# First mixer: gelu as one ScalarE function, bias on VectorE, one panel rounded by GpSimd; three small moves in the second and fourth mixer

## The chip, the cores and the metric

The kernel is one program on one core of a Trainium2 chip. The metric is the device time of one execution in microseconds (us). The core's engines run side by side, each through its own instruction queue in order: TensorE (PE; its weight loads are listed as PEld), VectorE (DVE), ScalarE (ACT), GpSimd (POOL) and SyncE (SP, which issues DMAs here). They wait for one another by semaphores: an instruction raises a counter when it is done, and a waiting engine stands still, with all that is queued behind, until the counter is high enough.

## What is computed

A decoder trunk of four layers on a residual stream of 512 positions by 1024 features, in float32. Each layer is a token mixer followed by a gated feed-forward part (FFN) with 2816 hidden features. The mixers are, in this order, a Griffin block with the RG-LRU recurrence, a Mamba-2 state space mixer, sliding window attention, and HGRN2. The first is what the change is mostly about:

```python
def _rg_lru_mixer(h, w_in, conv_w, conv_b, w_gate, b_gate, lam, w_out):
    proj = h @ w_in
    gate_branch, xr = proj[..., :D_RNN], proj[..., D_RNN:]
    xc = _causal_dwconv(xr, conv_w, conv_b)                 # 4 taps
    xb = xc.reshape(bsz, s, LRU_BLOCKS, LRU_BLK)            # 10 blocks of 128
    gates = jnp.einsum('bsnc,nce->bsne', xb, w_gate) + b_gate
    r, i = sigmoid(first half of gates), sigmoid(second half)
    log_a = -LRU_C * r * jax.nn.softplus(-lam)
    a = jnp.exp(log_a)
    u = jnp.sqrt(-jnp.expm1(2.0 * log_a)) * (i * xc)
    _, hs = lax.associative_scan(_linear_combine, (a, u), axis=1)
    y = jax.nn.gelu(gate_branch) * hs
    return y @ w_out
```

The second mixer convolves, applies silu and exponentials of running sums, and normalises; the fourth takes tanh and silu gates, builds a chunked linear recurrence and normalises each of 8 heads by the mean of the squares of its output.

## The kernel before

**Tiling.** Activations are held transposed, features on the 128 partitions and 512 positions along the row. A matrix product is worked tile by tile: one output tile of 128 features fills one PSUM bank (512 float32). For precision each weight and each activation is split in two, a rounded "big" part (float32r) and a bfloat16 "rest", so an input tile is 8 matmuls of big parts (line 307) and 8 of rests (line 317); output tiles are the same at lines 349 and 353.

**The panels.** The weights come from DRAM in panels, one per tile, in a ring of four slots. For panel n SP issues the DMA (line 248) when the split of panel n-4 is done; ScalarE writes the big part (line 259, `round_until`, called by `round_ahead`), which needs the slot's old panel used by TensorE (`panel_used`); GpSimd subtracts it from the panel to get the rest (line 278, four pieces), which raises `panel_split`. The places at which `round_ahead` stands in ScalarE's queue are written out by hand.

**The first mixer.** Ten blocks j = 0 to 9, each with two tiles: `raw_tile(j)` = 2j (the branch that is convolved) and `gate_tile(j)` = 2j+1 (the gelu branch). TensorE's order (`lru_tensor`) is: tile raw(j), the two gate products of block j-1 (`gates`, lines 909 and 911, plain float32), tile gate(j); after gate(9) the first part of output tile 0, gates(9), then output tiles 1 to 3 and last the `lru_tail` products (line 366), which need the last two blocks. Banks 0 to 3 rotate over the tiles, banks 5 and 6 hold the gate products, banks 4, 7 and (for j = 9) 5 the block's result y.

VectorE's iteration j (`lru_vector`), in order: `raw(j)` (tile times 1/rms, line 1018), `rest(j-4)` (1084), `tap(j,0)`, `rooted(j-3)` (1062), `tap(j,1)`, `driven(j-3)` (1069), `tap(j,2)` (all taps line 1029), `scan(j-3)` (1074), `gated(j-1)` (1055), `inner(j-1)` (1043), `joined(j-3)` (1080), `gate(j)` (1037), `gelu(j-1)` (1048). After the loop comes a tail for blocks 6 to 9, written out.

ScalarE's iteration j (`lru_scalar`): `bias(j)` (943: the last tap and the bias of the convolution), round a panel, `gates(j-1)` (962, 964: two Tanh), `decay(j-1)` (973 Exp, 974 Tanh), round a panel, `gelu(j-1)` (955, a Tanh), `high(j-3)` (983), `square(j)` (949), and for even j `root(j-2)` (979: one Sqrt over a pair of blocks). So gelu is built of a square, a product, a Tanh and a product. Exp and Tanh lie in one function table and Sqrt in another, hence a table load before each Sqrt and before the next Tanh (ACT_TABLE_LOAD rows of lines 979 and 962). The tail after the loop is gates(9), decay(9), gelu(9), root(8), high(7), the rounding of panel 24 (`round_ahead(..., "lru_out", 0)`), high(8), high(9), the rounding of panel 25.

**The second mixer.** `ssd_scalar` replays a list of events made by `ssd_events`. At positions 10, 20, 30 and 40 (`SSD_TURN`) a group's head work begins; the first Exp of a head (`seg`, line 1539) needs the Exp table, the Silu of the tiles (1520) needs another, and the loads stand where the function is first needed. `spread` (1532) follows, and TensorE's `out` (1397) waits for it.

**The fourth mixer.** VectorE's queue begins with eight small operations, waits for 1/rms, clears two buffers (lines 2058 and 2059), waits for a mask and then takes the first tile (2071). For each head h, tail step 3 squares the output twice (line 2013: float32 and rounded), VectorE subtracts (2143), and step 4 averages over the partitions with two float32r matmuls (1941, 1943).

Of the kernel before, what the change touches and what calls it, by code (L numbers as in the profile page):

```python
# [129 lines left out]
def release(g):  # L130

    if g >= 2 * LRU_T:
        return g
    j = g // 2
    return min(g + 1, 2 * LRU_T - 1) if g % 2 else max(g - 1, 0)


class Core:
# [80 lines left out]
    def free(self, job, i):  # L219

        g = self.tile0[job] + i
        return g + 1 if g < 4 else 4 + release(g - 4) + 1

    def evicted(self, job, i):

        return 4 + release(self.tile0[job] + i) + 1
# [262 lines left out]
def part_squares(dve, k, c):  # L489
# [3 lines left out]
    dve.wait_ge(k.s("sq_parted"), c + (HG_H if c == 2 * DEPTH - 1 else 0))  # L493
# [119 lines left out]
def norm_in_parts(pe, k, l):  # L613

    parted = 2 * l + (HG_H if l == DEPTH - 1 else 0)
# [209 lines left out]
GELU_A = float(np.sqrt(2.0 / np.pi))  # L825
GELU_B = GELU_A * 0.044715
# [46 lines left out]
def lru_tensor(pe, k):  # L873
# [27 lines left out]
    def gates(j):  # L901
# [3 lines left out]
        if j:  # L905
            pe.wait_ge(k.s("lru_decay"), 2 * j)
            pe.wait_ge(k.s("lru_gated"), j)
# [29 lines left out]
def lru_scalar(act, k):  # L937
# [3 lines left out]
    def bias(j):  # L941
        act.wait_ge(k.s("lru_raw"), j + 1)
        act.activation(k.ps[:, k.bank(job, raw_tile(j)), :], b.raw[:, j % 2, 3:], ACT.Identity,
                       bias=k.p("lru_conv_b", j), scale=k.p("lru_conv_w", j + 3 * LRU_T)
                       ).then_inc(k.s("lru_biased"), 1)

    def square(j):
        act.wait_ge(k.s("lru_gate"), j + 1)
        act.activation(k.ps[:, k.bank(job, gate_tile(j)), :], b.gate[:, j % 4, :], ACT.Square,
                       scale=float(np.sqrt(GELU_B))).then_inc(k.s("lru_gate_sq"), 1)  # L950

    def gelu(j):
        act.wait_ge(k.s("lru_inner"), j + 1)
        inner = k.ps[:, k.bank(job, gate_tile(j)), :]
        act.activation(inner, inner, ACT.Tanh).then_inc(k.s("lru_gate_tanh"), 1)

    def gates(j):
# [4 lines left out]
        act.activation(r, r, ACT.Tanh, bias=b.half_bias[:, bass.ds(j, 1)], scale=0.5).then_inc(k.s("lru_gates_read"), 1)  # L962
# [4 lines left out]
    def decay(j):  # L967
        r, u = k.ps[:, 5, :], j % 4
        rate, quarter = b.half_rate[:, bass.ds(j, 1)], b.quarter_rate[:, bass.ds(j, 1)]
        act.wait_ge(k.s("lru_gates_read"), 2 * j + 1)  # L970
        if j >= 4:
            act.wait_ge(k.s("lru_y"), lru_step(j - 4, SCANNED))
# [12 lines left out]
    for j in range(LRU_T):  # L985
# [6 lines left out]
        if j:  # L992
            gelu(j - 1)
# [1846 lines left out]
```

## Time and profile before

| what | value |
|---|---|
| time, median of 3 runs | 1744.08 us (1743.40 to 1744.37) |
| time of the profiled execution | 1743.81 us, its span in the trace 1741.9 us |
| PE busy | 1708.2 us, 98% of the span |
| DVE, ACT, POOL busy | 1151.8, 1104.5 and 1229.3 us |
| first mixer, until the last products of its input and tail | about 0 to 149 us of the span |

A profile page comes from one execution. "Busy" is the union of an engine's instruction times. In a timeline row stand the start and the length in us, engine, line and operation, what it writes and reads, the number of merged instructions (x), and in brackets how long the engine was idle before it and who released it. Start-to-start distances are a little less than the lengths, as the ends of neighbouring instructions overlap: 0.60 us where a VectorE row says 0.68.

### The profile page before, as it was taken

Reading aid. Unit: us, or ns where it says so; the run is one execution under the profiler, and the core shown is the slowest. Engines: PE = TensorE matmul, PEld = TensorE weight load, DVE = VectorE, ACT = ScalarE, POOL = GpSimd, SP = SyncE. Lnnn points to the kernel's source line nnn. Section 1 sums busy time; section 2 is a strip of 40 time slices with the busy share of each in tenths; the row PEclk is TensorE's granted clock in tenths of the full one; section 3 lists DMA queues with packets and bytes.
Section 4 is the critical chain, followed back from the end, with each engine's and each line's share of the span. In section 5 each row is a group of like instructions: output and inputs, shape, how many; then the busy total and the mean of one; then the engine's idle time right before and its main releaser. Section 6 shows DMA issues by size and latency. Waiting matters only on the chain.

```text
span 1741.9 us, 27143 instructions
## 1 busy us (share of the span) xinstructions
PE 1708.2 (98%) x9708; PEld 1030.1 (59%) x9708; DVE 1151.8 (66%) x1977; ACT 1104.5 (63%) x1584; POOL 1229.3 (71%) x1772
## 2 busy tenths in 40 slices
PE   7989999999999999999999999999999999999999
PEld 3546666655555556666665666666656665566665
DVE  6886777328888864777418968776248886677720
ACT  7877666456877846666545776665455665866632
POOL 6856777877456647877877667778866554777785
PEclk9999999999999999999999999999999999999999
DMA  7323444446233315444444114444443332344453
GB/s 263 120 80 127 153 150 143 154 151 182 68 96 100 107 61 168 157 145 146 144 158 135 50 57 144 146 150 153 150 128 98 98 98 74 123 155 145 146 156 122
DMA packets 65614, 226.53 MB, mean 130 GB/s; under 512 B 8149, under 2 KB 9045, under 8 KB 65109
## 3 DMA queue, kind: packets, MB, share of 16 engines
q1 hardware_dynamic: 64236, 221.89, 40.0%
q10 hardware_dynamic: 1245, 2.92, 0.6%
q8 instruction: 78, 1.28, 0.3%
q14 instruction: 55, 0.45, 0.1%
HBM read 222.48 MB, written 2.10 MB: 129 GB/s over the span
## 4 chain that ended last, share of the span: by engine, by line
PE 81%; DVE 8%; ACT 6%; issue 4%; POOL 1%; DMA 0%; SPq 0%; DVEq 0%; ACTq 0%; POOLq 0%
PE psum L307 25%; PE psum L317 24%; PE psum L349 13%; PE psum L353 12%; DVE psum L1660 1%; ACT w_big L259 1%; PE psum L2328 1%; PE psum L2364 1%; ACT psum L1504 1%; PE psum L1888 1%; ACT L1539 1%; ACT psum L1539 1%; PE psum L1933 1%; DVE arena L1705 1%; PE psum L2345 0%
## 5 line engine op out<-in xcount | busy, mean ns | idle before, releaser
L278 POOL TENSOR_TENSOR w_rest<-w_panel,w_big 128x256 bf16<-128x256 f32 x1660 | 1169.3, 741 | 435.2 <-ACT w_big L259 434.6
L307 PE MATMUL psum<-x_big,w_big 128*128 128x512 f32 x2248 | 651.1, 423 | 9.0 <-ACT x_big L399 6.9
L317 PE MATMUL psum<-x_rest,w_rest 128*128 128x512 bf16 x2248 | 556.1, 382 | 1.9 <-DVE x_rest L502 1.9
L259 ACT ACTIVATE w_big<-w_panel 128x1024 fp32r<-128x1024 f32 (+1 forms) x415 | 418.4, 1032 | 171.3 <-PE psum L353 100.0
L307 PEld LDWEIGHTS psum<-x_big,w_big 128*128 128x128 f32 x2248 | 415.4, 189 | 130.0 <-issue 21.6
L317 PEld LDWEIGHTS psum<-x_rest,w_rest 128*128 128x128 bf16 x2248 | 188.2, 98 | 281.6 <-issue 100.1
L735 DVE SCALAR_TENSOR_TENSOR psum<-ffn_raw,params,psum 128x512 f32<-128x512 f32 x352 | 264.4, 751 | 7.2 <-ACT psum L689 1.0
L727 DVE TENSOR_TENSOR ffn_raw<-psum,rstd 128x512 f32<-128x512 f32 x176 | 121.2, 691 | 128.9 <-PE psum L317 119.8
L689 ACT ACTIVATE psum<-ffn_raw,params 128x512 f32<-128x512 f32 x176 | 137.4, 782 | 101.5 <-DVE ffn_raw L727 101.1
L349 PE MATMUL psum<-g_big,w_big 128*128 128x512 f32 x704 | 199.6, 423 | 0.0
L569 DVE SCALAR_TENSOR_TENSOR x_resid<-psum,x_resid 128x512 f32<-128x512 f32 x64 | 43.8, 688 | 224.2 <-PE psum L353 216.2
L353 PE MATMUL psum<-g_rest,w_rest 128*128 128x512 bf16 x704 | 170.0, 381 | 0.0
L349 PEld LDWEIGHTS psum<-g_big,w_big 128*128 128x128 f32 x704 | 132.8, 189 | 36.4
L696 ACT ACTIVATE g_big<-psum 128x512 fp32r<-128x512 f32 x88 | 52.5, 597 | 109.8 <-DVE psum L744 109.7
L353 PEld LDWEIGHTS psum<-g_rest,w_rest 128*128 128x128 bf16 x704 | 61.2, 98 | 88.0 <-issue 26.8
L349 PE MATMUL psum<-y_big,w_big 128*128 128x512 f32 x320 | 106.9, 456 | 1.0 <-ACT w_big L259 0.5
L502 DVE SCALAR_TENSOR_TENSOR x_rest<-x_big,psum 128x512 bf16<-128x512 f32 x64 | 43.9, 686 | 90.9 <-ACT psum L403 90.8
L353 PE MATMUL psum<-y_rest,w_rest 128*128 128x512 bf16 x320 | 90.1, 383 | 0.8 <-POOL w_rest L278 0.8
L349 PEld LDWEIGHTS psum<-y_big,w_big 128*128 128x128 f32 x320 | 60.1, 191 | 16.3 <-issue 3.9
L399 ACT ACTIVATE x_big<-x_resid,shifted_gain 128x512 fp32r<-128x512 f32 x64 | 45.5, 711 | 32.7 <-DVE x_resid L569 31.5
L744 DVE TENSOR_TENSOR psum<-psum,ffn_silu_out 128x512 f32<-128x512 f32 x88 | 61.5, 699 | 7.0 <-ACT ffn_silu_out L712 4.1
L748 DVE SCALAR_TENSOR_TENSOR g_rest<-g_big,psum 128x512 bf16<-128x512 f32 x88 | 59.9, 680 | 2.7 <-ACT g_big L696 2.7
(276 smaller groups left out, 1666.1 us busy)
## 6 DMA issues: line engine op xcount, KB each, us to landing
w_panel<-in_up SPq DMA_DIRECT2D x176, 512.0 KB, 3.5
w_panel<-in_dn SPq DMA_DIRECT2D x64, 448.0 KB, 3.2
w_panel<-in_ssd_in SPq DMA_DIRECT2D x41, 512.0 KB, 3.5
w_panel<-in_dn SPq DMA_DIRECT2D x32, 512.0 KB, 3.5
w_panel<-in_hgrn_in SPq DMA_DIRECT2D x32, 512.0 KB, 3.5
w_panel<-in_lru_in SPq DMA_DIRECT2D x18, 512.0 KB, 3.5
w_panel<-in_ssd_out SPq DMA_DIRECT2D x16, 512.0 KB, 3.4
w_panel<-in_swa_in SPq DMA_DIRECT2D x12, 512.0 KB, 3.5
```

Of the source, the lines that this page charges most:

```text
L259: act.activation(k.w1[:, slot, 0:words], k.w[:, slot, 0:words], ACT.Copy, scale=(SHIFT - 1) / SHIFT).then_inc(k.s("panel_big"), 1)
L278: rest = pool.tensor_tensor(k.w2[:, slot, a], k.w[:, slot, a], k.w1[:, slot, a].bitcast(F32), ALU.subtract)
L307: pe.matmul(out, k.w1[:, slot, q * m:(q + 1) * m], k.x1[:, q, :], start=q == 0, stop=False)
L317: mm = pe.matmul(out, k.w2[:, slot, q * m:(q + 1) * m], k.x2[:, q, :], start=False, stop=q == DT - 1)
L349: pe.matmul(out, k.w1[:, slot, (q - p0) * P:(q - p0 + 1) * P], y1[:, q, :], start=q == 0, stop=False)
L353: mm = pe.matmul(out, k.w2[:, slot, (q - p0) * P:(q - p0 + 1) * P], y2[:, q, :], start=False, stop=q == kt - 1)
L689: act.activation(out, k.ffn_raw[:, j % 2, half, 2:], ACT.Identity, bias=k.p("ffn_conv_b", j + (l * 2 * FF_T + half * FF_T)), scale=k.p("ff ...
L696: act.activation(k.g1[:, j, :], k.ps[:, lin_bank(j), :], ACT.Copy, scale=1 / SHIFT).then_inc(k.s("ffn_hi"), 1)
L727: dve.tensor_tensor(k.ffn_raw[:, j % 2, half, 2:], k.ps[:, k.bank(job, i), :], k.rstd[:, :], ALU.mult).then_inc(k.s("banks_free"), 1)
L735: dve.scalar_tensor_tensor(out, k.ffn_raw[:, j % 2, half, tap:tap + S], k.p("ffn_conv_w", j + ((l * 3 + tap) * 2 * FF_T + half * FF_T)), o ...
L744: dve.tensor_tensor(out, out, k.ffn_silu[:, j % 2, :], ALU.mult).then_inc(k.s("ffn_gated"), 1)
L748: dve.scalar_tensor_tensor(k.g2[:, j, :], k.g1[:, j, :].bitcast(F32), 1 - SHIFT, k.ps[:, lin_bank(j), :], ALU.mult, ALU.add).then_inc(k.s( ...
```

## The change

- **First mixer, ScalarE.** `bias`, `square` and the Tanh of gelu go. Instead `gelu(j)` is one activation by the function Gelu_apprx_tanh, in place in the SBUF buffer `b.gate`; both of a pair are done right behind the pair's Sqrt. The r gate's Tanh now writes the SBUF buffer `b.root` instead of leaving its result in PSUM bank 5; Exp and the second Tanh of `decay` read it there, and the second Tanh, in place, waits for Exp. So the next block's gate product waits for the two gate Tanh and no longer for `decay`.
- **First mixer, VectorE.** `bias(j)` is a tensor_scalar (SBUF to PSUM) right behind `raw(j)`. `inner` and `gelu` go; `gate(j)` itself frees the bank. `joined` is a plain product. The tail has another order, and blocks 8 and 9 are worked as (a+1)*wu in SBUF (`grown`) and then times the root (`scaled`).
- **First mixer, panels.** Panel 23 is rounded by GpSimd (four tensor_scalar pieces) ahead of its split; ScalarE skips it, and rounds panel 24 after high(8) and high(9), not before. The out-of-order bank release (`release`) goes.
- **Second mixer.** ScalarE loads the Exp table by hand ahead of the bias activation that precedes the first Exp of a group (three places).
- **Fourth mixer.** The two clearings and the wait for the masks move from before the first tile to behind the second. For the last two heads the squares are averaged by one plain float32 matmul, without the rounded square and the subtraction.

```diff
+POOL_ROUNDS = 2 * LRU_T - 1 + RING
 def weights_gpsimd(pool, k, n, between=None):
     slot, words = n % RING, PANELS[n][2]
+    if n == POOL_ROUNDS:
+        pool.wait_ge(k.s("panel_used"), n - RING + 1)
+        pool.wait_ge(k.s(f"panel_landed{slot}"), 16 * (n // RING + 1))
+        pool.wait_ge(k.s("panel_big"), k.rounds(n) - 1)
+        for at in range(0, words, PIECE):
+            a = slice(at, min(at + PIECE, words))
+            big = pool.tensor_scalar(k.w1[:, slot, a], k.w[:, slot, a], (SHIFT - 1) / SHIFT, 1.0, ALU.mult, ALU.mult)
+        big.then_inc(k.s("panel_big"), 1)
...
 lru_tensor, gates(j):
-            pe.wait_ge(k.s("lru_decay"), 2 * j)
+            pe.wait_ge(k.s("lru_gates_read"), 2 * j)
...
 lru_scalar:
-    def bias(j): ...
-    def square(j): ...
     def gelu(j):
-        act.wait_ge(k.s("lru_inner"), j + 1)
-        inner = k.ps[:, k.bank(job, gate_tile(j)), :]
-        act.activation(inner, inner, ACT.Tanh).then_inc(k.s("lru_gate_tanh"), 1)
+        act.wait_ge(k.s("banks_free"), k.evicted(job, gate_tile(j)))
+        gate = b.gate[:, j % 4, :]
+        act.activation(gate, gate, ACT.Gelu_apprx_tanh).then_inc(k.s("lru_gelu"), 1)
     def gates(j):
-        act.activation(r, r, ACT.Tanh, bias=..., scale=0.5).then_inc(k.s("lru_gates_read"), 1)
+        if j >= 4:
+            act.wait_ge(k.s("lru_y"), lru_step(j - 4, SCANNED))
+        act.activation(b.root[:, j % 4, :], r, ACT.Tanh, bias=..., scale=0.5).then_inc(k.s("lru_gates_read"), 1)
     def decay(j):
-        r, u = k.ps[:, 5, :], j % 4
+        r, a = b.root[:, j % 4, :], b.a[:, j % 4, :]
-        act.activation(b.a[:, u, :], r, ACT.Exp, bias=rate, scale=rate).then_inc(k.s("lru_decay"), 1)
-        act.activation(b.root[:, u, :], r, ACT.Tanh, bias=quarter, scale=quarter).then_inc(k.s("lru_decay"), 1)
+        act.activation(a, r, ACT.Exp, bias=rate, scale=rate).then_inc(k.s("lru_decay"), 1)
+        act.wait_ge(k.s("lru_decay"), 2 * j + 1)
+        act.activation(r, r, ACT.Tanh, bias=quarter, scale=quarter).then_inc(k.s("lru_decay"), 1)
     for j in range(LRU_T):
-        bias(j)
         round_ahead(act, k, job, raw_tile(j))
         if j:
             gates(j - 1)
             decay(j - 1)
-        round_ahead(act, k, job, gate_tile(j))
-        if j:
-            gelu(j - 1)
+        if j < LRU_T - 1:
+            round_ahead(act, k, job, gate_tile(j))
         if j >= 3:
             high(j - 3)
-        square(j)
         if j >= 2 and j % 2 == 0:
             root(j - 2)
+            gelu(j - 2)
+            gelu(j - 1)
     gates(LRU_T - 1)
     decay(LRU_T - 1)
-    gelu(LRU_T - 1)
     root(LRU_T - 2)
     high(LRU_T - 3)
-    round_ahead(act, k, "lru_out", 0)
+    gelu(LRU_T - 2)
+    gelu(LRU_T - 1)
     for j in range(LRU_T - 2, LRU_T):
         high(j)
+    k.rounded += 1
+    act.wait_ge(k.s("panel_split"), k.split(job, gate_tile(LRU_T - 1) + RING))
     round_ahead(act, k, "lru_out", 1)
...
 lru_vector:
+    def bias(j):
+        dve.wait_ge(k.s("lru_raw"), j + 1)
+        dve.tensor_scalar(k.ps[:, k.bank(job, raw_tile(j)), :], b.raw[:, j % 2, 3:], k.p("lru_conv_w", j + 3 * LRU_T),
+                          k.p("lru_conv_b", j), ALU.mult, ALU.add).then_inc(k.s("lru_tapped"), 1)
-    def inner(j): ...
-    def gelu(j): ...
+    def grown(j):
+        wu = b.wu[:, j % 4, :]
+        dve.scalar_tensor_tensor(wu, b.a[:, j % 4, :], 1.0, wu, ALU.add, ALU.mult).then_inc(k.s("lru_y"), 1)
+    def scaled(j):
+        dve.tensor_tensor(lru_y(k, j), b.wu[:, j % 4, :], b.root[:, j % 4, :], ALU.mult).then_inc(k.s("lru_y"), 1)
     for j in range(LRU_T):
         raw(j)
+        bias(j)
...
             gated(j - 1)
-            inner(j - 1)
         if old:
             joined(j - 3)
         gate(j)
-        if mid:
-            gelu(j - 1)
-    rest(six); inner(nine); rooted(seven); gated(nine); driven(seven); gelu(nine); scan(seven); joined(seven)
-    rooted(eight); rooted(nine); driven(eight); driven(nine); rest(seven); scan(eight); scan(nine)
+    rooted(seven); driven(seven); rest(six); scan(seven); gated(nine); joined(seven)
+    grown(eight); grown(nine); scaled(eight); scaled(nine); scan(eight); rest(seven); scan(nine)
     joined(eight); joined(nine); rest(eight); rest(nine)
...
 ssd_scalar, evict(n):
+            if n - 1 in SSD_TURN:
+                act.preload_act_table_set(LOG_EXP)
             act.wait_ge(k.s("ssd_raw"), n + 1)
...
+HG_PARTED = HG_H - 2
 hgrn_tensor, tail(h, 4):
+        elif t == 4 and h >= HG_PARTED:
+            pe.wait_ge(k.s("hgrn_sq"), HG_PARTED + h + 1)
+            pe.matmul(k.ps[:, 4, :], k.c("mean"), k.sq[:, h % 2, :], start=True, stop=True
+                      ).then_inc(k.s("hgrn_sum"), 1)
 hgrn_vector:
     norm_vector(dve, k, 6)
-    chain(dve.memset(b.attn, 0.0))
-    chain(dve.memset(b.near, 0.0))
-    dve.wait_ge(k.s("mixer_landed"), 112)
...
         elif i == 3:
             dve.scalar_tensor_tensor(q, raw, ...)
+            if h == 0:
+                chain(dve.memset(b.near, 0.0))
+                chain(dve.memset(b.attn, 0.0))
+                dve.wait_ge(k.s("mixer_landed"), 112)
```

(The diff is cut: tail calls are joined on one line, and unchanged arguments are shortened.)

## Rows read from the trace of the kernel before

**Rows 1.** The page, its first part: busy us, share, count.
```profile
PE 1708.2 (98%) x9708; PEld 1030.1 (59%) x9708; DVE 1151.8 (66%) x1977; ACT 1104.5 (63%) x1584; POOL 1229.3 (71%) x1772
```

**Rows 2.** Timeline of PE, 0 to 175 us: start, length, line, shape, [idle before, releaser].
```profile
35.48 1.10 PE L909 MATMUL psum<-arena 128*128 128x512 f32 x2 [0.65 <-ACT arena L974]
...
53.80 1.02 PE L909 MATMUL psum<-arena 128*128 128x512 f32 x2
...
62.71 1.02 PE L909 MATMUL psum<-arena 128*128 128x512 f32 x2
...
72.28 1.10 PE L909 MATMUL psum<-arena 128*128 128x512 f32 x2 [0.52 <-DVE arena L1055]
...
111.24 1.10 PE L909 MATMUL psum<-arena 128*128 128x512 f32 x2 [1.51 <-DVE arena L1055]
...
127.22 0.73 PE L366 MATMUL psum<-y_big 128*128 128x512 f32 x2 [1.57 <-DVE y_rest L1084]
```

**Rows 3.** Timeline of DVE, 60 to 130 us.
```profile
62.16 0.68 DVE L1080 SCALAR_TENSOR_TENSOR psum<-arena,psum 128x512 f32<-128x512 f32 x1
...
67.14 0.76 DVE L1029 SCALAR_TENSOR_TENSOR psum<-arena,params,psum 128x512 f32<-128x512 f32 x1 [1.92 <-ACT psum L943]
...
71.46 0.67 DVE L1055 SCALAR_TENSOR_TENSOR arena<-psum,arena 128x512 f32<-128x512 f32 x1
...
81.83 0.68 DVE L1080 SCALAR_TENSOR_TENSOR psum<-arena,psum 128x512 f32<-128x512 f32 x1
```

**Rows 4.** Timeline of ACT, 60 to 135 us.
```profile
64.09 1.28 ACT L979 ACT_TABLE_LOAD   x1
65.38 1.06 ACT L979 ACTIVATE arena<-arena 128x1024 f32<-128x1024 f32 x1
66.35 0.77 ACT L943 ACTIVATE psum<-arena,params 128x512 f32<-128x512 f32 x1
...
68.11 1.28 ACT L962 ACT_TABLE_LOAD   x1
69.40 0.66 ACT L962 ACTIVATE psum<-psum,arena 128x512 f32<-128x512 f32 x1
...
124.31 1.06 ACT L259 ACTIVATE w_big<-w_panel 128x1024 fp32r<-128x1024 f32 x1 [4.56 <-PE psum L353]
```

**Rows 5.** Groups of instructions by line and form, whole span: busy us, mean ns.
```profile
L943 ACT ACTIVATE psum<-arena,params 128x512 f32<-128x512 f32 x10 | 7.8, 775 | 4.2 <-DVE arena L1018 4.2
L1967 ACT ACTIVATE arena<-arena 128x512 f32<-128x512 f32 x8 | 5.1, 632 | 28.0 <-DVE arena L2071 28.0
L1734 DVE COPY x_sqsum<-x_sq 128x512 f32<-128x512 f32 x1 | 0.4, 415 | 0.0
L2458 DVE TENSOR_SCALAR arena<-arena,params 128x512 f32<-128x512 f32 x2 | 2.0, 984 | 0.0
L376 POOL TENSOR_SCALAR y_big<-arena 128x256 fp32r<-128x256 f32 x8 | 3.2, 404 | 0.7
```

**Rows 6.** Timelines of ACT and PE, 434 to 452 us, second mixer.
```profile
443.11 0.78 ACT L1504 ACTIVATE psum<-arena,params 128x512 f32<-128x512 f32 x1 [4.06 <-DVE arena L1648]
446.73 0.94 PE L1397 MATMUL psum<-arena 128*128 128x128 f32 x6 [0.49 <-ACT arena L1532]
```

**Rows 7.** Timelines of DVE and PE, 1272 to 1312 us, start of the fourth mixer.
```profile
1291.21 0.91 DVE L2058 MEMSET arena<- 128x1024 f32 x1 [0.28 <-DVE arena L2056]
1292.55 0.69 DVE L2071 TENSOR_TENSOR arena<-psum,rstd 128x512 f32<-128x512 f32 x1
1287.86 1.08 PE L609 MATMUL psum<-x_sqsum,consts 128*128 128x512 f32 x2
1296.30 0.65 PE L1877 MATMUL psum<-arena 128*32 128x64 f32 x32 [1.10 <-DVE arena L2077]
```

**Rows 8.** Timeline of PE, 1440 to 1510 us, end of the fourth mixer.
```profile
1477.15 0.50 PE L1941 MATMUL psum<-x_sq_high,mean_big 128*128 128x512 f32 x1 [1.18 <-ACT x_sq_high L2013]
1477.87 0.50 PE L1943 MATMUL psum<-x_sq_parts,mean_big 128*128 128x512 f32 x1 [0.22 <-DVE x_sq_parts L2143]
```

More of the change, by code:

```diff
@@ L127 @@
 POOL_SQUARES = range(1, 6)
[L130 to L135, printed above, removed]
 class Core:
@@ L961, in gates @@
         act.wait_ge(k.s("lru_r_done"), j + 1)
-        act.activation(r, r, ACT.Tanh, bias=b.half_bias[:, bass.ds(j, 1)], scale=0.5).then_inc(k.s("lru_gates_read"), 1)
+        if j >= 4:
+            act.wait_ge(k.s("lru_y"), lru_step(j - 4, SCANNED))
+        act.activation(b.root[:, j % 4, :], r, ACT.Tanh, bias=b.half_bias[:, bass.ds(j, 1)], scale=0.5
+                       ).then_inc(k.s("lru_gates_read"), 1)
         act.wait_ge(k.s("lru_i_done"), j + 1)
@@ L1037, in gate @@
         dve.tensor_tensor(b.gate[:, j % 4, :], k.ps[:, k.bank(job, gate_tile(j)), :], k.rstd[:, :], ALU.mult
-                          ).then_inc(k.s("lru_gate"), 1)
-    def inner(j):
-        dve.wait_ge(k.s("lru_gate_sq"), j + 1)
-        bank = k.ps[:, k.bank(job, gate_tile(j)), :]
-        dve.scalar_tensor_tensor(bank, bank, GELU_A, b.gate[:, j % 4, :], ALU.add, ALU.mult
-                                 ).then_inc(k.s("lru_inner"), 1)
-    def gelu(j):
-        dve.wait_ge(k.s("lru_gate_tanh"), j + 1)
-        dve.scalar_tensor_tensor(b.gate[:, j % 4, :], k.ps[:, k.bank(job, gate_tile(j)), :], 1.0, b.gate[:, j % 4, :],
-                                 ALU.add, ALU.mult).then_inc(k.s("banks_free"), 1)
+                          ).then_inc(k.s("banks_free"), 1)
     def gated(j):
@@ L1107, in lru_vector @@
         gate(j)
-        if mid:
-            gelu(j - 1)
     six, seven, eight, nine = range(LRU_T - 4, LRU_T)
+    rooted(seven)
+    driven(seven)
     rest(six)
-    inner(nine)
-    rooted(seven)
+    scan(seven)
     gated(nine)
-    driven(seven)
-    gelu(nine)
-    scan(seven)
     joined(seven)
-    rooted(eight)
-    rooted(nine)
-    driven(eight)
-    driven(nine)
+    grown(eight)
+    grown(nine)
+    scaled(eight)
+    scaled(nine)
+    scan(eight)
     rest(seven)
-    scan(eight)
     scan(nine)
@@ L2011, in tail @@
                 act.wait_ge(k.s("hgrn_sum"), h)
-            for out in (k.sq[:, h % 2, :], k.sq_high[:, :]):
+            for out in (k.sq[:, h % 2, :], k.sq_high[:, :])[:2 if h < HG_PARTED else 1]:
                 act.activation(out, k.ps[:, 7, :], ACT.Square, scale=mean_scale(P)).then_inc(k.s("hgrn_sq"), 1)
@@ L2140, in tail @@
                                          ).then_inc(k.s("hgrn_state"), 1)
-        elif t == 3:
+        elif t == 3 and h < HG_PARTED:
             dve.wait_ge(k.s("hgrn_sq"), 2 * h + 2)
```

38 lines of the change are left out of this document (14 added, 24 removed).

## The prediction

> **What bounds the kernel.** First the page: PE is busy 98% of the span [rows 1], so a change can win only the 34 us in which PE stands still, and only by taking a wait of PE away; what it saves on ACT or DVE is worth nothing elsewhere. Then PE's timeline, to place those waits. In the first mixer the gate products of blocks 3 and 4 start 8.90 us apart (53.80, 62.71), with no wait between: that is PE's own pace for two tiles and a gate pair. From there to block 9 they start 9.7 us apart (five intervals from 62.71 to 111.24), and two waits of 1.5 us stand at the end, for `gated(8)` at 111.24 and for `rest(9)` at 127.22 [rows 2]. If PE never waited from block 0 on, its path would be: gates(1) at 34.43 (35.48 less 1.05 that it lost against a tight tile of 5.08), gates(2) to (8) each 8.90 later, at 96.73, gates(9) 8.0 later at 104.7 (one tile and the first 12 output matmuls), and the last products 13.8 after it, at 118.5 instead of 127.22. So the first mixer holds 8.7 us at most.
>
> Why does PE wait there? DVE's timeline shows it: in every odd iteration DVE stands 1.92 us at its first tap for ACT's `bias` [rows 3], because ACT does high, square, a table load, Sqrt and only then bias [rows 4]. DVE and ACT chase each other: `joined` ends at 62.84 and two iterations later at 82.51, 19.67 us for two blocks against PE's 17.8. That loop is the bound from block 5 on.
>
> **The change, first mixer.** I follow the loop with new contents. T is the end of `joined` in an even iteration, G the start of `gated` in the next.
>
> *From T to G, on ACT.* Before: 62.84 to 71.46, 8.6 us. Now: high 0.62; load 1.29 (64.09 to 65.38); Sqrt 0.97 (65.38 to 66.35) plus 0.1, because a load waits until its forerunner has ended; a load 1.29 for gelu; two gelu; a rounding 1.06; a load 1.29 back (68.11 to 69.40); Tanh r 0.59 and Tanh i 0.65 [rows 4]. The trace has no Gelu. Its price: a Tanh of the same size, SBUF to SBUF and in place, is 0.63 [rows 5], 0.54 start to start; from below none of it can be less than 0.5, from above I allow the 0.78 of an activation with pointers [rows 5]. I take 0.54 each. Sum 9.0 us. The rows show Exp and Tanh sharing a table, and cannot show whether gelu's table also holds Tanh. If it does, the load back moves behind the two Tanh: G comes 1.3 earlier and `high` and with it `rest` 1.3 later in the second half, so the loop keeps its length to 0.1 us; only PE's last gate product comes earlier.
>
> A table switch costs 1.29 us here, from the start of a load to the start of what follows it, and at most 0.1 us before it [rows 4]. The Trainium skill, "ScalarE: Activation LUTs", section "What ACT_TABLE_LOAD costs", says 1283 ns for the load and about 1380 ns for a drain, 2.66 us for every switch. The load agrees with the trace; the drain does not show in it. By that page the three switches would make T to G 13.1 us; that is a rival below.
>
> *From G to the next T, on DVE.* Before: 71.46 to 82.51, 11.05 us [rows 3]. In it stood `inner` twice and `gelu` once, 0.60 each, and a wait of 0.34 for bias: less 2.1. New: one `bias`. The nearest rows to its price are far apart: a copy of this size 0.42, a tensor_scalar with pointers from SBUF to SBUF 0.98 [rows 5], the taps with a pointer 0.66 start to start. I take 0.67 as the result goes to PSUM like the taps'. Sum 9.6 us (9.3 to 9.9). In this stretch `rest` needs ACT's high, which comes 2.95 after G (Exp, now a completed wait, Tanh, a rounding, high), and DVE reaches it at 3.06: just covered; every further 0.1 on ACT is paid here.
>
> The Trainium skill, "VectorE: DVE Perf Modes", section "Mode 2×_2P — use both read ports for one tensor", gives single-source float32 operations two elements a cycle if both sides are SBUF. `bias` writes PSUM, so by that rule it stays at the slow rate; the copy row at 0.42 has SBUF on both sides and agrees.
>
> *The walk.* Two blocks now take 9.0 + 9.6 = 18.6 us instead of 19.67, still over PE's 17.8. Until block 4 PE leads: gates(3) at 52.23, so raw(4) starts on DVE at 52.25, and eleven operations later (7.45: nine of about 0.62, a scan of 1.13, the last 0.68) T = 59.7. Two rounds: 96.9. Then G = 105.9, the `gated(8)` for which PE's gates(9) wait, until 106.6: here PE stands about 1.9 us. *Tail* from G: gates(9) on PE to G+2.7, its Tanh to 3.3, Exp, wait and Tanh to 4.7, load and Sqrt to 7.0; then DVE: two `scaled` 1.2, scan 1.13, rest 0.6, scan 1.2, two `joined` 1.3, ACT's high 0.7, rest(9) 0.7, with hand-overs G+14.1 = 120.0 (before 16.8 from 110.42). The gelu pair lies beside scaled and scan. High(8) no longer stands behind the rounding of panel 24, which waited 4.56 us for PE [rows 4]. PE without waits would be there at 106.6+13.8 = 120.4 by its own work, so the last products start at about 120.2, 7.0 us earlier than 127.22. If gelu's table holds Tanh, gates(9) comes at 105.3 and the end at 119.5. First mixer: −7.1 us.
>
> *Moved past queues.* Panel 23: GpSimd adds four pieces of 0.40 [rows 5], with hand-overs 1.9 us, then 3.0 for the split. It is ready to begin at 106 (panel 22 split), done at 111; output tile 3 needs it at about 115. Hidden by 4 us; without that cover the cost is what exceeds it. SP's DMA of panel 27 waits for this split, which was done at 114.8 before: no later. Panel 24: rounded after high(9), 119.2 to 120.2, split on GpSimd to 123.2; panel 25 to 126.1. PE needs the rests of output tile 4 about 5.6 us after the last products start, 125.8: hidden by 2.6 us, tile 5 by 4. The new wait of ACT for `panel_split` is long met, only those two roundings stand behind it. The r-Tanh's wait for scan(j-4) is met iterations before. The bank release by `gate(j)` is earlier than before. `gates` not waiting for `decay` gives the 0.65 at 35.48 [rows 2] and is in the walk.
>
> **Second mixer.** The load goes into ACT's idle 4.06 us ahead of L1504 [rows 6]. Exp, spread and thereby PE's out come 1.28 earlier; PE's wait there is 0.49 and PE is next. Three such places (0.49, 0.48, 0.50): −1.5 us. Bounds: 0, if the automatic load stays as well, to −1.5.
>
> **Fourth mixer, start.** The first tile's operation moves from 1292.55 to 1291.21, 1.34 earlier, Tanh and gates on ACT with it. The clearings then run while DVE waits for ACT. PE's wait at L1877 is 1.10 [rows 7]; it goes: −1.1. The levels behind follow the same chain of DVE, shifted alike.
>
> **Fourth mixer, end.** For head 7 one square (0.59) falls before the sum. Before: L1941 at 1477.15, L1943 at 1477.87 and PE free at 1478.21 [rows 8]. Now: at 1476.65 a float32 matmul, 0.91 as for L609 (length 1.08, next start 0.91 later) [rows 7], PE free at 1477.56: −0.65, and the root's chain ends equally earlier. Head 6: 0.1 (two matmuls of 0.34 and waits of 0.34 against 0.91). Together −0.8 (−0.3 to −0.9).
>
> **Sum.** 7.1 + 1.5 + 1.1 + 0.8 = 10.5 us. The profiled execution took 1743.81, so 1733.3; the median of the runs is 0.27 higher, so 1733.3 to 1733.6. I say 1733.4.
>
> **Rivals.**
> - *PE becomes the bound in the first mixer.* If the loop closes faster (copy-like bias, gelu's table with Tanh, no collisions with GpSimd), the last products start at 118.5: −8.7, total −12.1: 1731.7. For it: the loop misses PE's pace by only 0.8 per pair. Against: the tail alone is 14.1 after G.
> - *The loop keeps its length.* ACT does more in one lump (Sqrt, two loads, two gelu); if T to G grows by another 1.1 (gelu at 0.78, a late panel), two blocks stay at 19.7. Then start and tail remain: 1.6 at the start and 2.7 in the tail, 4.3, with 3.4 elsewhere −7.7, less what the lump costs once more before gates(9) (1.1): −6.6, 1737.2. For it: `rest` is covered by only 0.1.
> - *A move does nothing*: the automatic load of the second mixer stays, or the levels of the fourth give 1.1 back later: one of them lost, 1734.5 to 1735.
> - *Slower: each table switch in the burst is paid twice,* where I count one load. Place: between T and G, three switches per pair, and one in the tail; two loops, the last T to G and the tail are ten on the path. At one more load of 1.29 [rows 4] each that is +12.9: last products at 133.1, 5.9 later than before, less 3.4: 1746.3. It decides from 10.5/10 = 1.05 us a switch on. Against: the gaps at L979 and L962 are within 0.1 us of one load [rows 4].
>
> By that page's 2.66 us a switch the time would be 1747; the trace so far speaks against it.
>
> **Chances.** Forecast 0.55 (own range 1731.8 to 1735.2), PE-bound 0.13, loop keeps its length 0.17, a move lost 0.07, slower by the switches 0.04, and 0.04 that an unseen wait eats it all to within 0.2%. A time within 0.2%, 3.5 us, cannot be told from no change. So faster 0.91, same 0.04, slower 0.05. The range: 1731.0 to 1738.0 leaves out the last two cases and a part of the edges.
>
> **What would show it.** Right: no L943 group on ACT; gelu rows of 0.6; gates starting 8.9 apart to block 4 and about 9.3 after; PE's wait at gates(9) of 1 to 2 us; last products at 119 to 121; ACT tables three loads per pair; no wait before L1397; L1877 without wait. Wrong: bias rows near 1 us, an idle PE before line 353 for panel 23 or 24, gaps around loads, or DVE waiting for `high` by more than 0.5 us.

## The result, and the profile after

The changed kernel takes 1730.3 us (median of 4 runs, 1729.93 to 1731.1) against 1743.9 us before (4 runs, 1743.4 to 1744.37). The ratio is 0.9923, 95% interval 0.9907 to 0.9938. The forecast was 1733.4 us in a range of 1731.0 to 1738.0: the direction was right and the time lies 0.7 us below the range, so the size was wrong. The profiled executions, 1743.81 and 1729.93 us, differ by 13.9 us where the sum of the forecast had 10.5. Of all executions told below two ran at a lower mean granted clock, one of the kernel with the earlier rounding (1755.82 us at 0.949, the profiled one, so its trace is not used) and one of the changed kernel run again (1908.65 us at 0.851); the medians leave both out.

The page of the changed kernel, its first part, beside [rows 1]:

```profile
PE 1704.1 (99%) x9708; PEld 1031.6 (60%) x9708; DVE 1148.4 (66%) x1965; ACT 1098.1 (64%) x1566; POOL 1230.8 (71%) x1776
```

The page counts 9708 matmul rows on PE as before (the float32 sum of heads 6 and 7 is listed as two each). Its busy time fell by 4.1 us although nothing was taken from it: a group that starts after a stall is told about 0.1 us longer (1.10 against 1.02 for the gate products, 0.94 against 0.83 for the heads below), and fewer start that way. PE stands still for 24.0 us instead of 33.7. The stages, each from a PE start to a PE start in the two profiled executions:

```
stage                                             before   after   measured  forecast
span start to gates(0)                             29.35   28.86     -0.49      0
first mixer, gates(0) to the last products         97.87   90.74     -7.13     -7.1
second mixer, three distances of group starts     169.04  164.82     -4.22     -1.5
fourth mixer, norm sum to the first transposes     31.41   30.01     -1.40     -1.1
fourth mixer, head 6 and the end                                     -0.64     -0.8
everything else                                                      +0.1       0
```

Four of the five terms stand within 0.5 us; the second mixer gave nearly three times its term. The 0.49 before gates(0) is not of the change: the other kernels' profiles in this document begin that stage between 28.70 and 29.31 us.

*First mixer.* Timeline of PE in the changed kernel (columns as in [rows 2]):

```profile
28.86 1.02 PE L910 MATMUL psum<-arena 128*128 128x512 f32 x2
...
34.18 1.02 PE L910 MATMUL psum<-arena 128*128 128x512 f32 x2
...
96.50 1.02 PE L910 MATMUL psum<-arena 128*128 128x512 f32 x2
...
105.11 1.10 PE L910 MATMUL psum<-arena 128*128 128x512 f32 x2 [0.43 <-DVE arena L1039]
...
119.60 0.73 PE L369 MATMUL psum<-y_big 128*128 128x512 f32 x2 [0.74 <-DVE y_rest L1081]
```

From gates(1) to gates(8) the products stand 8.9 us apart without a wait: seven intervals in 62.32 us. The waits of 1.51 and 1.57 in [rows 2] are 0.43 and 0.74. So PE is bound by its own work up to block 8.

What set DVE's pace before, ACT's bias [rows 3], is gone. ACT in one turn, from the end of `joined` on (compare [rows 4]):

```profile
78.29 0.60 ACT L975 ACTIVATE y_big<-psum 128x512 fp32r<-128x512 f32 x1 [1.92 <-DVE psum L1077]
78.90 1.28 ACT L971 ACT_TABLE_LOAD   x1
80.20 1.06 ACT L971 ACTIVATE arena<-arena 128x1024 f32<-128x1024 f32 x1
81.28 1.28 ACT L945 ACT_TABLE_LOAD   x1
82.57 1.15 ACT L945 ACTIVATE arena<-arena 128x512 f32<-128x512 f32 x2
83.63 1.04 ACT L251 ACTIVATE w_big<-w_panel 128x1024 fp32r<-128x1024 f32 x1
84.58 0.67 ACT L954 ACTIVATE arena<-psum,arena 128x512 f32<-128x512 f32 x1
85.14 0.65 ACT L957 ACTIVATE psum<-psum,arena 128x512 f32<-128x512 f32 x1
85.81 1.28 ACT L964 ACT_TABLE_LOAD   x1
```

Two things are to be seen. The load comes behind the two Tanh of the gates (L954, L957) and ahead of Exp (L964): gelu's table holds Tanh too, the case that the prediction left open. And two gelu start and end within 1.15 us: 0.63 and 0.62 long, the second 0.54 behind the first. DVE in the same turn and the next:

```profile
77.58 0.67 DVE L1077 TENSOR_TENSOR psum<-arena,psum 128x512 f32<-128x512 f32 x1
...
79.62 0.81 DVE L1016 TENSOR_SCALAR psum<-arena,params 128x512 f32<-128x512 f32 x1
80.34 0.68 DVE L1081 SCALAR_TENSOR_TENSOR y_rest<-y_big,psum 128x512 bf16<-128x512 f32 x1
...
85.82 0.69 DVE L1039 SCALAR_TENSOR_TENSOR arena<-psum,arena 128x512 f32<-128x512 f32 x1
...
90.23 0.69 DVE L1081 SCALAR_TENSOR_TENSOR y_rest<-y_big,psum 128x512 bf16<-128x512 f32 x1 [0.89 <-ACT y_big L975]
...
104.28 0.69 DVE L1039 SCALAR_TENSOR_TENSOR arena<-psum,arena 128x512 f32<-128x512 f32 x1 [0.63 <-ACT psum L957]
```

`bias` (L1016) is 0.81 long and the next row starts 0.72 later. `gated` comes 7.6 us after the end of `joined` (78.25 to 85.82; 8.6 before). In the other half DVE now waits 0.89 for ACT's high, which stands later by the moved load. Ends of `joined` are 18.45 us apart for two blocks, before 19.67.

*Second mixer.* PE's timeline before (not among the rows ahead of the prediction, except the first) and after: the products behind each head's Exp, four heads of one group.

```profile
446.73 0.94 PE L1397 MATMUL psum<-arena 128*128 128x128 f32 x6 [0.49 <-ACT arena L1532]
...
453.60 0.94 PE L1397 MATMUL psum<-arena 128*128 128x128 f32 x6
...
460.47 0.94 PE L1397 MATMUL psum<-arena 128*128 128x128 f32 x6
...
467.34 0.94 PE L1397 MATMUL psum<-arena 128*128 128x128 f32 x6
```

```profile
438.38 0.83 PE L1390 MATMUL psum<-arena 128*128 128x128 f32 x6
...
444.96 0.83 PE L1390 MATMUL psum<-arena 128*128 128x128 f32 x6
...
451.54 0.83 PE L1390 MATMUL psum<-arena 128*128 128x128 f32 x6
...
458.24 0.94 PE L1390 MATMUL psum<-arena 128*128 128x128 f32 x6
```

Before, the heads stand 6.87 apart, and only the first row has a bracket. After, they stand 6.58, 6.58 and 6.70 apart. That is a gain in every head, of which the three brackets of 0.49, 0.48 and 0.50 told only the first, and that one too low: counted from the start of its group the first head comes 0.64 earlier. ACT has the early load in its idle time (compare [rows 6]): Exp (L1534) starts 0.72 after bias, where a load stood between.

```profile
431.37 1.28 ACT L1497 ACT_TABLE_LOAD   x1
435.42 0.78 ACT L1499 ACTIVATE psum<-arena,params 128x512 f32<-128x512 f32 x1 [2.77 <-DVE arena L1643]
436.14 1.03 ACT L1534 ACTIVATE psum<-psum 128x512 f32<-128x512 f32 x2
```

*Fourth mixer.* The products that waited 1.10 us [rows 7] start without a wait, 7.39 us after the norm sum where it was 8.44. At the end one float32 sum stands in place of two matmuls with waits [rows 8], and still waits for its one square:

```profile
1283.32 0.65 PE L1873 MATMUL psum<-arena 128*32 128x64 f32 x32
...
1463.43 1.12 PE L1937 MATMUL psum<-x_sq,consts 128*128 128x512 f32 x2 [0.69 <-ACT x_sq L2013]
```

### The profile page after: what moved, and what is told of

The parts are those of the page before. It is cut to its first block, busy times and chain, and to the rows that moved or that the text cites. A ratio compares the mean times of both kernels' runs of the same rounds, so it can differ in the third digit from the quotient of the medians.

```text
span 1728.1 us, 27117 instructions
## 1 busy us (share of the span) xinstructions
PE 1704.1 (99%) x9708; PEld 1031.6 (60%) x9708; DVE 1148.4 (66%) x1965; ACT 1098.1 (64%) x1566; POOL 1230.8 (71%) x1776
## 4 chain that ended last, share of the span: by engine, by line
PE 83%; ACT 7%; DVE 6%; issue 3%; POOL 1%; DMA 0%; SPq 0%; DVEq 0%; ACTq 0%; POOLq 0%
PE psum L310 26%; PE psum L320 25%; PE psum L352 13%; PE psum L356 12%; DVE psum L1655 1%; ACT w_big L251 1%; PE psum L2329 1%; PE psum L1884 1%; PE psum L2365 1%; ACT psum L1499 1%; ACT L1534 1%; PE psum L1929 1%; DVE arena L1700 1%; ACT psum L1534 1%; PE psum L2346 0%
```

## Experiments

The parts of the change were built one at a time into the kernel before, and parts were taken back out of the changed kernel. The kernel before ran beside each set: 1743.36 us beside the first four, 1743.59 beside the next four, 1744.38 beside the last three. Each ratio is to that.

### The second mixer's table load alone

```diff
 (act, second mixer, before a tile's bias; true once per group)
+if n - 1 in SSD_TURN:
+    act.preload_act_table_set(LOG_EXP)
 act.wait_ge(k.s("ssd_raw"), n + 1)
```

> The kernel before with nothing but the three hand-placed Exp table loads in the second mixer. Measure: PE start to start from the first transposes of one group (L1352) to those of the next, 57.01 us before, 55.63 after. Theory A (PE was tied to the ACT-DVE loop of Exp and taps through all four heads of a group, by waits too short to be listed, so the whole load length of 1.28 us comes back): 55.6 for each of two intervals, the mixer 4.0 to 4.3 us shorter, time 4.0 to 4.3 below before. Rival B (only the listed waits of 0.49 fall; the other 2.8 us came from the new first mixer or a placement in time): 56.5, mixer 1.5 shorter, time 1.5 below.

Measured: 1739.15 us, ratio 0.9976 (0.9967 to 0.9985), 4.2 us faster. The group starts are 55.60 and 55.62 apart instead of 57.01 and 57.03. PE's heads:

```profile
445.43 0.83 PE L1397 MATMUL psum<-arena 128*128 128x128 f32 x6
...
452.01 0.83 PE L1397 MATMUL psum<-arena 128*128 128x128 f32 x6
...
465.30 0.94 PE L1397 MATMUL psum<-arena 128*128 128x128 f32 x6
```

As theory A had it, this one edit of two lines gives 4.2 us by itself, with nothing of the first mixer in it. The surplus over the forecast is of this stage, and not a consequence of what comes earlier.

### The same load with half of its head start taken back

Theory: before, each head was bound by a loop of ACT and DVE, as long as its rows say: DVE L1705 twice 1.20, taps 2.24, hand-over 0.18, Silu 0.54, bias 0.80, load 1.30, Exp 0.61, together 6.87. PE's own pace is 6.58. The early load brings Exp 1.37 us nearer to bias (2.09 from row to row before, 445.20 less 443.11; now 0.72), a head start once per group; PE's products gain 0.64 at the first head, and the loop eats the rest at 0.29 per head. If so, a smaller head start is used up sooner and the last heads are 6.87 apart again. The kernel adds an activation and a wait of its own behind each early load.

```diff
 act.wait_ge(k.s("ssd_raw"), n + 1)
+if n - 1 in SSD_TURN:
+    act.activation(ssd_conv(k, n)[:, 0:128], b.raw[:, i % 2, 3:131], ACT.Identity, ...)
+    act.wait_ge(...)   # for that activation's end
```

> As the previous kernel, with an extra 128-column bias activation (and a wait for it) behind each early load, which takes about 0.35 us of the head start of 1.28 away. Theory A (gain equals head start as long as PE uses it up): intervals of 55.9 to 56.0, that is 1.0 to 1.1 gained per group and 3.1 in all. Rival B (a fixed gain once the first listed wait is gone): no different from the previous kernel by more than 0.05 per group, or 56.5 as by the listed wait alone.

Measured: 1740.05 us, ratio 0.9982 (0.9972 to 0.9992). The first Exp comes 9.34 us after the group start, 8.84 without the addition: 0.50 of the head start is gone, and the groups are 56.12 and 56.08 apart, 0.5 longer. (Expected were 0.35 taken away and 55.9 to 56.0; the addition cost more, the gain still equals what is left of the head start.) Heads:

```profile
445.59 0.83 PE L1397 MATMUL psum<-arena 128*128 128x128 f32 x6
...
452.22 0.94 PE L1397 MATMUL psum<-arena 128*128 128x128 f32 x6
...
459.09 0.94 PE L1397 MATMUL psum<-arena 128*128 128x128 f32 x6
...
465.96 0.94 PE L1397 MATMUL psum<-arena 128*128 128x128 f32 x6
```

The first interval is 6.63, then 6.87 and 6.87: the loop is back as soon as the head start is used up. Length 0.94 in place of 0.83 marks the heads that stalled, where no bracket does. So the theory holds and its rival, a fixed gain, does not: a head start of 0.87 gives 0.89 and 0.95 per group, one of 1.37 gives 1.41 in both, and with the latter the fourth head is the first that stalls.

### The first mixer alone

The whole of the first mixer's part, without the small moves elsewhere; against the changed kernel:

```diff
-if n - 1 in SSD_TURN: act.preload_act_table_set(LOG_EXP)
-HG_PARTED = HG_H - 2
+HG_PARTED = HG_H
 (fourth mixer: the clearings and the wait for 112 back ahead of tile 0)
```

> The first mixer's part alone (gelu function, bias on VectorE, GpSimd's rounding, tail), second and fourth mixer as before. Theory A: gates(0) to the last products 97.87 us before becomes 90.7 as in the changed kernel, 7.1 shorter, and everything behind is shifted by that alone: time 7.0 to 7.6 below before. Rival B: the second mixer's intervals shorten by themselves to 55.6 as it starts earlier: time about 10 below.

Measured: 1736.26 us, ratio 0.9958 (0.9941 to 0.9975), 7.1 us faster; gates(0) to the last products 90.76 us, and the groups of the second mixer 57.02 and 57.05 apart as before.

```profile
105.27 1.10 PE L910 MATMUL psum<-arena 128*128 128x512 f32 x2 [0.45 <-DVE arena L1039]
...
119.76 0.73 PE L369 MATMUL psum<-y_big 128*128 128x512 f32 x2 [0.75 <-DVE y_rest L1081]
```

So 7.1 here and 4.2 above add up to 11.3 of the 13.6 us.

### The fourth mixer's start alone

```diff
-chain(dve.memset(b.attn, 0.0)); chain(dve.memset(b.near, 0.0)); dve.wait_ge(... 112)   # ahead of tile 0
+if h == 0: the same three, behind tile 0's operation
```

> Only the move of the two clearings in the fourth mixer. Forecast was 1.1 us, the changed kernel's trace showed 1.40 by the end of the first head. Expected: the span from the sum matmul L609 to the first transposes of the tail (L1920, 1319.27 before) 1.4 shorter, and 1.2 to 1.3 left at 1459, as some 0.15 came back in between in the changed kernel; time 1.2 to 1.4 below. Rival: 1.1, the rest due to another part.

Measured: 1741.85 us, ratio 0.9992 (0.9981 to 1.0002), so the time alone does not settle it. The trace does: from the norm sum to the first transposes 29.92 us, before 31.41. But this stretch scatters without the move too, 30.86 and 30.85 in the first and fifth kernel of this section, 31.41 and 31.40 in the second and third. With the move it is 29.92 to 30.03 in the seven traces read that have it. The gain is 0.8 to 1.5 us, and the traces show what it is made of. Up to the products that waited (norm sum to L1877) it is 8.44 to 8.46 without the move in all five kernels and 7.29 to 7.39 with it: the move itself gives 1.05 to 1.17. The scatter lies behind them, where the stretch takes 22.96 or 22.97 in three kernels, 22.40 or 22.41 in two, and 22.60 to 22.66 with the move. The rows place it in VectorE's products of two SBUF operands, here in the kernel before and in the first kernel of this section, at the same place:

```profile
1306.41 1.01 DVE L2101 TENSOR_TENSOR arena<-arena 128x256 f32<-128x256 f32 x1
```

```profile
1301.64 0.41 DVE L2103 TENSOR_TENSOR arena<-arena 128x256 f32<-128x256 f32 x1
```

In the kernel before, 31 of the 112 instructions of L2101 and L2103 take 0.94 to 1.01 us and 81 take 0.41 to 0.43. All 31 overlap a piece of GpSimd's split, by 0.66 us at least; of the 54 that overlap none, not one is long. In both rows shown a piece of GpSimd's starts within 0.01 us of VectorE's instruction: in the first VectorE's is long and GpSimd's piece takes 0.73, in the second VectorE's takes 0.41 and GpSimd's piece 1.02.

### The fourth mixer's end alone

```diff
+HG_PARTED = HG_H - 2
 (heads 6 and 7) one float32 matmul over the square; no split into high and rest
```

> Only the single float32 mean matmul for heads 6 and 7 of the fourth mixer. Forecast 0.8 us; the changed kernel shows 0.6 from the head-7 transposes (1474.14 before) to the last wait (1485.35). Expected: 0.6 there, and nothing or a loss of 0.1 at head 6, since one float32 matmul takes PE 0.91 against 2 x 0.34: time 0.5 to 0.7 below. Rival: 0.8, head 6 gains 0.1 too.

Measured: 1743.21 us, ratio 0.9998 (0.9988 to 1.0009): not to be told from nothing by time. In the trace head 7's transposes to the next norm sum take 36.79 instead of 37.38 (−0.59), and from head 6's transposes to head 7's it is 0.04 less, so neither the expected loss of up to 0.1 at head 6 nor the rival's 0.1 of gain.

### Bias back on ScalarE

All else of the change stays; bias is ACT's first operation of an iteration again.

```diff
+def bias(j): act.wait_ge(lru_raw, j + 1); act.activation(..., ACT.Identity, bias=..., scale=...)
 for j in range(LRU_T):
+    bias(j)
     round_ahead(act, k, job, raw_tile(j))
 (lru_vector: bias(j) goes; the first tap waits for ScalarE's bias)
```

> The changed kernel with the bias activation back on ScalarE (head of each iteration, as before), all else kept. By the loop of the prediction: bias then stands behind high, load, Sqrt, load and two gelu, so VectorE's first tap in odd iterations waits until about 6.1 us after joined (3.1 is what its own work needs), and the two gate Tanh move 0.7 further. Expected: two blocks take 19.5 to 20.5 us from block 4 on instead of 18.5, the last products start 2.5 to 5 us later than in the changed kernel, time 1733 to 1735.5. Rival (VectorE's load decides, ScalarE has room): 0.7 less on VectorE per block, same time or faster than 1730.

Measured: 1737.8 us, ratio 0.9963 (0.9948 to 0.9977). The first mixer is back at 97.80 us, so all of its gain is gone. Timelines of DVE and PE:

```profile
67.19 0.75 DVE L1034 SCALAR_TENSOR_TENSOR psum<-arena,params,psum 128x512 f32<-128x512 f32 x1 [4.11 <-ACT psum L944]
```

```profile
72.33 1.10 PE L910 MATMUL psum<-arena 128*128 128x512 f32 x2 [1.66 <-DVE arena L1049]
...
92.17 1.10 PE L910 MATMUL psum<-arena 128*128 128x512 f32 x2 [1.79 <-DVE arena L1049]
...
112.02 1.89 PE L910 MATMUL psum<-arena 128*128 128x512 f32 x2 [2.69 <-DVE arena L1049]
```

Two blocks take 19.8 us (72.33 to 92.17), as before and as expected; but the total was expected at 1733 to 1735.5, and the last products start 7.1 us later (97.80 against 90.74), not 2.5 to 5. Counted from gates(0), the products gates(5), gates(7) and gates(9) stand 2.1, 4.1 and 6.5 us later than in the changed kernel and the last products 7.1: each round of the longer loop costs PE another 2 us. What follows: with bias at the head of ScalarE's iteration, gelu by ScalarE's function and all the rest of the first mixer's change give 0.07 us. The operations that gelu's function spares DVE are spent in waiting 4.11 us at the first tap [rows 3: 1.92], because bias now stands behind a Sqrt, two loads and two gelu. In this order it is the move of bias to DVE that turns them into time. No run moves bias alone, with gelu built as before, and none puts bias elsewhere in ScalarE's queue; what either would give is open.

### Gate products waiting for decay again

```diff
-pe.wait_ge(k.s("lru_gates_read"), 2 * j)
+pe.wait_ge(k.s("lru_decay"), 2 * j)
```

> The changed kernel with TensorE's gate products waiting for decay again (Exp and second Tanh) and not only for the gate Tanh. Expected: in even iterations nothing, since decay is done before; at gates(1) 0.3 to 0.5 us; in odd iterations the load between Tanh and Exp puts decay's end 3.6 us after gated begins, behind PE's own time for gates: a wait of 2 to 3 us at gates(5), (7) and (9) unless slack covers it, last products 3 to 5 later: 1733.5 to 1735.5. Rival: covered by slack, under 0.5 us in all.

Measured: 1731.22 us, ratio 0.9928 (0.9909 to 0.9948); first mixer 91.95 us, 1.21 longer than with the change.

```profile
70.68 1.10 PE L910 MATMUL psum<-arena 128*128 128x512 f32 x2 [0.46 <-issue]
...
89.13 1.10 PE L910 MATMUL psum<-arena 128*128 128x512 f32 x2 [0.42 <-issue]
...
107.57 1.10 PE L910 MATMUL psum<-arena 128*128 128x512 f32 x2 [1.32 <-issue]
```

Neither side of the expectation: the shorter wait is worth 1.2 us in this trace (the time alone does not tell the kernel from the changed one), at the odd blocks, where a load and Exp stand between the gates' Tanh and the end of decay. Counted from gates(0), gates(9) stands 2.27 later than in the changed kernel; 1.06 of that comes back, as PE no longer waits at the last products, which follow 13.43 behind gates(9). At gates(1), where the prediction placed its gain of 0.65 [rows 2], it changes nothing: 5.32 us from gates(0) with either wait.

### Panel 24 rounded before the last two `high`

```diff
 gelu(LRU_T - 2); gelu(LRU_T - 1)
+act.wait_ge(k.s("panel_split"), ...); round_ahead(act, k, "lru_out", 0)
 for j in range(LRU_T - 2, LRU_T): high(j)
-act.wait_ge(k.s("panel_split"), ...); round_ahead(act, k, "lru_out", 0)
 round_ahead(act, k, "lru_out", 1)
```

> The changed kernel with panel 24 rounded before high(8) and high(9), as before. Expected: the rounding waits for TensorE until about 117.1 and lasts 1.04, so high(8) starts at 118.2 instead of 117.6, the last products 0.5 to 0.6 us later; time 0.5 below to 0.7 above the changed kernel's. Rival: it gives the whole 1.57 of the wait before back.

Measured: 1731.58 us, ratio 0.993 (0.9911 to 0.995); first mixer 91.63 us, 0.89 longer. ACT, then PE:

```profile
117.87 1.06 ACT L251 ACTIVATE w_big<-w_panel 128x1024 fp32r<-128x1024 f32 x1 [1.84 <-issue]
118.84 1.06 ACT L975 ACTIVATE y_big<-psum 128x512 fp32r<-128x512 f32 x2
```

```profile
120.79 0.73 PE L369 MATMUL psum<-y_big 128*128 128x512 f32 x2 [1.62 <-DVE y_rest L1082]
```

The rounding takes ACT's place ahead of `high`, and PE's last wait grows from 0.74 to 1.62: this piece of the order is worth 0.9 us in this trace, more than the 0.5 to 0.6 expected and less than the rival's 1.57; the interval of the time holds the changed kernel's ratio too. The other pieces of the first mixer's change, the order of VectorE's tail and panel 23 on GpSimd, were not built alone.

### Going further, beside the changed kernel again

The changed kernel leaves PE two waits at the first output tile behind the fourth mixer (0.53 for ACT's rounding, 0.77 for GpSimd's split). One kernel rounds that panel ahead of ACT's wait for a free bank; a second also places the last head's diagonal blocks after the copy that PE's transposes wait for.

```diff
+if job == "hgrn_out" and o == 0:
+    round_ahead(act, k, job, last)
 act.wait_ge(k.s("banks_free"), k.evicted(job, o))
```

> The changed kernel; in addition ScalarE rounds panel 4 of the fourth mixer's output before it waits for the first residual addition, not behind it. In the changed kernel TensorE waits 0.53 us for that panel's big part and 0.77 for its rest. Expected: both go, 1.2 to 1.3 us from the tail's transposes to the next FFN's sum matmul (36.78 in the changed kernel), time 1.0 to 1.4 below it. Rival: the split on GpSimd is bound by the panel before or the residual chain is later by the rounding's 1.04: gain under 0.4.

Measured: 1729.93 us, ratio 0.9916 (0.99 to 0.9933).

```diff
-if n < len(LEVELS): return
+if n < len(LEVELS) or h == HG_H - 1: return      # last head: placed(h) behind the copy to i_t
```

> As the previous kernel, and for the last head of the fourth mixer ScalarE copies the transposed input before it puts the four diagonal blocks in place, not after. In the changed kernel TensorE waits 0.74 us there and 0.23 for what follows from it. Expected: 0.7 to 0.9 more, between the last transposes (17.31 after the transposes of head 6 in the changed kernel) and the head's output products. Rival: the blocks' placing, now 0.6 later, or the state chain on VectorE is next and takes it back: under 0.3.

> The changed kernel unaltered, on the same chip as the two others, for the comparison: 1730.3 as before, first mixer 90.7 us from gates(0) to the last products, second mixer's intervals 55.6.

Measured: both edits together 1729.8 us, ratio 0.9916 (0.99 to 0.9933); the changed kernel beside them 1730.81 us, ratio 0.9923 (0.9907 to 0.994). PE in the changed kernel run again, then with both edits:

```profile
1472.30 2.14 PE L352 MATMUL psum<-y_big,w_big 128*128 128x512 f32 x8 [0.54 <-ACT w_big L251]
...
1475.20 1.90 PE L356 MATMUL psum<-y_rest,w_rest 128*128 128x512 bf16 x8 [0.76 <-POOL w_rest L281]
```

```profile
1459.74 0.94 PE L1923 MATMUL psum<-arena 128*128 128x128 f32 x6 [0.67 <-ACT arena L2011]
...
1474.62 1.90 PE L356 MATMUL psum<-y_rest,w_rest 128*128 128x512 bf16 x8 [0.77 <-POOL w_rest L281]
```

The wait of 0.54 is gone, the 0.77 stays though ACT rounds earlier. The traces of both kernels show one chain: GpSimd's split begins 0.07 or 0.08 us behind the end of ACT's rounding (1471.66 to 1471.73, in the changed kernel 1472.25 to 1472.33) and takes four pieces, 2.8 us; and the rounding, 0.59 earlier now, waits 1.59 us for PE's release of the panel's slot. So PE's second wait is bound by PE's own last use of that slot. From the last head's output products to the next norm sum it is 32.79 us against 33.49, −0.7 where 1.2 to 1.3 was expected. The second edit brings the transposes forward by 0.9 us and a new wait of 0.67 for the copy of `k_end` takes its place; the output products come 20.56 us after head 6's transposes, before 20.58. So it gives nothing. The version with both edits has the lowest median, but its interval overlaps that of the changed kernel: 0.7 us are in the trace, 1.0 in the medians.

## Why the prediction was right and where it was wrong

**Where it failed.** The step is "PE's wait there is 0.49 and PE is next. Three such places (0.49, 0.48, 0.50): −1.5 us. Bounds: 0 [...] to −1.5". It took PE's bracket at the first head of a group [rows 6] as all that the group had to give. The mechanism was right, the load moves into ACT's idle time and PE's wait goes, but the term was 4.2 us. The other three heads stalled as well, about 0.29 each, in gaps without a bracket, since the loop of ACT and DVE takes 6.87 per head. In the changed kernel the first head comes 0.64 earlier in its group (11.10 us after the group's start, before 11.74) and the next three win 0.29, 0.29 and 0.17: 1.39 us, and the three distances shrank by 1.38, 1.40 and 1.44. The distance of PE's starts before, 6.87, was there to be read; that PE itself needs only 6.58 no head of that stage showed, but then the upper bound had to be the head start, 1.37 per group and 4.1 in all; a bound equal to the estimate is none. With that end the range would have reached 2.6 us lower, to 1728.4.

**First mixer, −7.13 against −7.1.** The total fits better than its pieces, and in part by luck: for the case that came, gelu's table with Tanh, the prediction had 119.5 or −7.7, and the sum took −7.1, near its other case.

- T to G (the end of `joined` to the start of the next `gated`): 7.6 us, not 9.0. The prediction named the case (gelu's table holds Tanh) and its size, 1.3 less; it came so, gelu at 0.54 from start to start as taken.
- The loop: 18.45 for two blocks against 18.6. As said for that case, what G gains returns as the wait of 0.89 for `high`.
- PE's last gate product waits 0.43 instead of 1.9, at 105.11 (forecast with Tanh in gelu's table: 105.3).
- Tail from G: 15.3 us (104.28 to 119.54) for 14.1. Exp's load now stands in it, 1.29. End of it 119.6 against 119.5 forecast for this case and 120.2 for the other. As gates(0) was 0.49 earlier, the stretch is 90.74 against 90.15.
- gates(0) to (1) is 5.32 us, not the tight 5.08 from which PE's own path was built. On the other hand the last products follow gates(9) by 13.43 without a wait in the kernel whose gate products wait for decay, where that path took 13.8. The two misses nearly cancel, so the rival's floor of 118.5 is not refuted.
- "`gates` not waiting for `decay` gives the 0.65 at 35.48" is wrong: gates(1) comes 0.81 earlier than before, but with the old wait just as early. What gave it was not separated.
- `bias` on DVE: 0.72 start to start where 0.67 was taken, from ends of 0.42 and 0.98. The nearest row, the taps, was the right choice. (The two instructions behind the 0.98, L2458, run while GpSimd splits, so that price may hold a delay such as the one under "The fourth mixer's start alone".) The rule of the Trainium skill, "VectorE: DVE Perf Modes", section "Mode 2×_2P — use both read ports for one tensor", agrees: with PSUM as its result the operation runs at the slow rate, 0.72 against the copy's 0.42.

**Table switches.** Every switch in the turn shown above costs 1.29 to 1.30 us from the load's start to the next row's (78.90 to 80.20, 81.28 to 82.57, 85.81 to 87.10), and ACT idles at most 0.02 ahead of it. The slower rival, 1746.3, does not show. Nor does the drain of some 1380 ns that the Trainium skill, "ScalarE: Activation LUTs", section "What ACT_TABLE_LOAD costs", adds to each switch; here the measurement decides against the page.

**Panels.** No row of PE up to 150 us waits for panel 23, 24 or 25 (the two brackets behind gates(8) are those shown); the cover of the moved roundings held. GpSimd's four pieces for panel 23 took 2.36 us (1.9 forecast) and its split ended at 111.31 (111).

**Fourth mixer.** The start gave 1.40 in this pair of traces against 1.1 forecast. The wait named in the prediction is 1.05 of it; the other 0.35 are fewer long rows of VectorE's products, which the prediction did not have. Some 0.15 came back by head 6. The end gave 0.60 + 0.04 against 0.65 + 0.1.

**The rivals.** That PE is the bound in the first mixer came true to block 8, and not beyond. Its time, 1731.7, lay nearest to the result, but for another reason: it had 1.6 us too much in the first mixer and 2.7 too little in the second. The others, at 1734.5 and above, each take away a gain that is in the trace.

## What to carry to other kernels

Where a stage repeats, compare the distance of the bound engine's starts with its distance in a stretch that waits for nothing: a loop of other engines only some tenths longer leaves gaps of 0.3 us, which no bracket shows. Here the listed waits were 1.5 us and the gain 4.2. A head start given once to such a loop comes back at the difference of the two paces per round until it is used up, so its upper bound is the head start, not the first wait. And an operation saved on an engine that waits for another counts only once the order around that wait is changed too: in the order tried here, gelu as one function gave nothing until bias left ScalarE.

## What was not expected of the hardware

ScalarE's table for gelu also serves Tanh: the load stands behind both gate activations, at 85.81, ahead of Exp. The same VectorE product of two SBUF operands takes 0.41 us or 0.94 to 1.01, and the long ones all overlap a piece of GpSimd's split: where both start within 0.01 us, either can be the long one. That is where the 0.55 between 30.86 and 31.41 us in the same code lies, all at a granted clock of 1.0. PE rows that follow a stall are told 0.08 to 0.11 us longer (in one case far more, 1.89 for 1.02), which makes the length itself a mark of a short wait.
